# Prompt attention of a hybrid decoder step: scores contract over the 64 rows of their head, and the queries of both heads are split at once into a ring of eight places

## The chip, the cores and the metric

The kernel runs on one core of one Trainium2 chip. The metric is the device time of one execution in microseconds (us). Engines are called as in the profile: PE is TensorE (PEld its weight loads), DVE is VectorE, ACT is ScalarE, POOL is GpSimd, SP is SyncE, which issues the DMAs.

## What is computed

One decoder layer for a prompt of 512 tokens and for 64 sample tokens over a cache. The change touches the attention of the prompt alone. There are 8 heads of 64 channels, and each head has four sets of queries, keys and values: the forgetting attention (fox) and three dilated groups. Cut to that part, the reference is:

```python
s = jnp.einsum('bqhd,bkhd->bhqk', qb, k).astype(jnp.float32) * scale
s = s + cb[..., :, None] - c[..., None, :]
p, _ = softmax_stats(s, kpos[None, :] <= qpos[:, None])
out = jnp.einsum('bhqk,bkhd->bqhd', p.astype(v.dtype), v)
...
s = jnp.einsum('nbqhd,nbkhd->nbhqk', qb, kband).astype(jnp.float32) * (D ** -0.5)
p, lse = softmax_stats(s, valid[None, :, None])
o = jnp.einsum('nbhqk,nbkhd->nbqhd', p.astype(v.dtype), vband)
...
a = jax.nn.softmax(jnp.stack(lses, 0), axis=0)
merged = jnp.einsum('gbsh,gbshd->bshd', a, o)
```

A score is the inner product of a query and a key over the 64 channels of one head.

## The kernel before, in words

The program has four stages, one after the other: `project_tokens`, `attend_sample`, `attend_prompt` (from about 1075 us to 1262 us of the profile) and `finish`. The change lies in `attend_prompt`.

Heads come in four pairs `p`, two heads `hh` to a pair. In SBUF the 64 channels of head 0 of a pair lie on partitions 0 to 63 and those of head 1 on partitions 64 to 127, for queries (`q_raw`) and keys (`k_raw`) alike. A pair is cut into 32 chunks `i`: head `i // 16`, query tile `i // 4 % 4` of 128 queries, and set `SET_ORDER[i % 4]`. A chunk has one to four key tiles of 128.

Every fp32 product is made of three products of split numbers: a high part `hi`, which ACT makes by a copy to fp32r, and the remainder `lo`, which DVE or POOL makes by a subtraction. For a chunk, `score` (L1793, matmuls at L1808) issues `q_hi*k_hi`, `q_lo*k_hi` and `q_hi*k_lo` into one PSUM bank; the queries are the stationary operand, the keys stream. So that one head's scores don't take in the other head's channels, the matmul contracts over all 128 partitions and the split queries are kept once for each head, with zeros on the other head's partitions: `q_hi` and `q_lo` have the form [128, 2 heads, 4 sets, 512]. POOL writes the zeros once, ahead of the loop (L1623 to L1630).

After `score`, DVE adds bias or mask and takes the maximum (`keep`, L1755), ACT exponentiates (L1677), DVE inverts the sums (L1773), ACT or POOL scales (L1684, L1610), PE transposes the probabilities tile by tile (`turn`, L1820, one plain fp32 transpose for each key tile), ACT and DVE split them (L1691, L1778), and PE multiplies with the values (`weigh`, L1842, three products for each key tile).

The order of work is written out by `straight`: each engine walks over the steps `n` (32 to a pair, each stage over 16 steps a head), and a stage that is `behind` b treats chunk `n - b` in step n. So PE does in each step, in this order, the three score products of chunk n - 16, the transposes of chunk n - 24, and the three value products of one key tile of an earlier chunk. Each engine runs its own instructions in order and waits on semaphores of the others. PE scores chunk 0 of a pair in a step n with n % 32 = 16 counted from that pair's own start; since a pair is 32 steps long, the stretch of 16 steps in which PE scores head 0 of pair 1 to 3 is at the same time the one in which the split inputs of step places 16 to 31 are made.

The splitting of the inputs is placed in these steps by hand: `Q_AT = (7, 18)` are the steps within a pair from which on ACT splits the four sets of head 0 and of head 1 (L1654), one set a step; `K_AT = 12` the same for the keys of both heads at once (L1660); `V_AT` for the values (L1669). The `lo` parts follow one step later: for head 0 and for the keys on POOL (L1589, L1595), for head 1 on DVE (L1734). Step places 18 to 21 of a pair lie in PE's scoring of its head 0. The first pair's head 0 and keys are split ahead of the loop by ACT and DVE (L1645, L1647, L1724, L1726). PE waits for `q_split[hh]` and `k_split` in the first four chunks of a head (L1796 to L1804).

SP loads the queries of the next pair in two halves of 64 partitions (`load_query_half`, L857): head 0 as soon as head 0 of this pair is split, head 1 behind the keys and behind a wait for `q_split[1]` (L1569).

The few lines that matter:

```python
for n, (q, k) in enumerate(((q_hi, k_hi), (q_lo, k_hi), (q_hi, k_lo))):
    last = pe.matmul(s_ps[:, i % BANKS, 0:len(tiles) * P], q[:, hh, s, qt * P:(qt + 1) * P], k[:, k_slot(p, i % 4), cols], start=(n == 0), stop=(n == 2))
```

Of the kernel before, what the change touches and what calls it, by code (L numbers as in the profile page):

```python
# [1388 lines left out]
COPY_BEHIND = WEIGH_BEHIND + 3 * WEIGH_STEP + 1  # L1389
Q_AT, K_AT = (7, 18), 12  # L1390
K_RING, V_RING = 5, 6
V_AT = (27, 28, 35, 36)
# [23 lines left out]
def attend_prompt(nc, a, sem, ident, o_t, qk_raw, pair_in, o_all, w_raw, slab_loaded, lead):  # L1416

    with ExitStack() as ctx:
# [24 lines left out]
        w0_hi, w0_lo = lead[2], lead[3]  # L1443
        q_hi = sb("q_hi", [P, 2, SETS, SEQ], F32R)
        q_lo = sb("q_lo", [P, 2, SETS, SEQ], F32R)
        k_hi = sb("k_hi3", [P, K_RING, SEQ], F32R)
# [12 lines left out]
        sample_kept, lead_hi, lead_w = sem("sample_kept3"), sem("lead_hi3"), sem("lead_w3")  # L1459
        in_small, zeroed = sem("in_small3"), sem("q_zeroed3")  # L1460
# [3 lines left out]
        q_split_hi, q_split = ([sem(f"{n}{hh}") for hh in range(2)] for n in ("q_split_hi3", "q_split3"))  # L1464
        k_split_hi, k_split, v_split_hi, v_split, bias_done = (
# [51 lines left out]
        def pieces(p, j):  # L1517

            return SETS * p + j + 1

        def k_slot(p, j):

            return (SETS * p + j) % K_RING
# [10 lines left out]
        def _(sp):  # L1534
# [14 lines left out]
            for p in range(PAIRS):  # L1549
                more = p + 1 < PAIRS  # L1550
                if more:
                    if p:
                        sp.wait_ge(q_split[0], pieces(p, SETS - 1))
                    else:
                        sp.wait_ge(first_lo, 2 * SETS)
                    hold(sp)
                    load_query_half(sp, a, qk_raw, pair_in, p + 1, 0)
                if p:
                    done(sp, kept, at_chunk(p - 1, 28))
                    hold(sp)  # L1560
                    load_bias(p, 1)
                if more:
                    if p:
                        sp.wait_ge(k_split, pieces(p, SETS - 1))
                    else:
                        sp.wait_ge(first_lo, 2 * SETS)
                    hold(sp)
                    load_pair_keys(sp, a, qk_raw, pair_in, p + 1)
                    sp.wait_ge(q_split[1], pieces(p, SETS - 1))  # L1569
                    hold(sp)  # L1570
                    load_query_half(sp, a, qk_raw, pair_in, p + 1, 1)
                    done(sp, kept, at_chunk(p, 12))
# [9 lines left out]
        def _(gp):  # L1582
            def split_lo(p, i):
                first = isinstance(p, int) and p == 0
                j = i - Q_AT[0]
                if 0 <= j < SETS and not first:
                    s = SET_ORDER[j]
                    gp.wait_ge(q_split_hi[0], pieces(p, j))
                    gp.tensor_tensor(q_lo[0:64, 0, s], q_raw[0:64, s], q_hi[0:64, 0, s].bitcast(F32), ALU.subtract).then_inc(q_split[0], 1)  # L1589
                j = i - K_AT  # L1590
# [29 lines left out]

            for done_before in (k_split, q_split[0]):
                gp.sem_inc(done_before, SETS)
            for s in SET_ORDER:  # L1623
                for x in (q_hi, q_lo):
                    gp.memset(x[64:128, 0, s].bitcast(F32), 0.0).then_inc(zeroed, 1)
            gp.wait_ge(zeroed, 2 * SETS)
            gp.wait_ge(in_small, N_SMALL)
            mask_diagonal(0, 0)
            for x in (q_hi, q_lo):
                gp.memset(x[0:64, 1].bitcast(F32), 0.0).then_inc(zeroed, 1)  # L1630
            gp.tensor_copy(o_all[:, :, SEQ:N_TOK], o_t[:].rearrange("p k q n -> p (k q) n")).then_inc(sample_kept, 1)
# [3 lines left out]
        def _(act):  # L1635
            for done_before in (k_split_hi, q_split_hi[0]):
                act.sem_inc(done_before, SETS)
            act.sem_inc(o_copied, 2)

            def split_inputs(p, i):  # L1640
                first = isinstance(p, int) and p == 0
                if first and i < SETS:
                    s = SET_ORDER[i]
                    act.wait_ge(q_in[0], 16)
                    act.activation(q_hi[0:64, 0, s], q_raw[0:64, s], ACT.Copy).then_inc(first_hi, 1)  # L1645
                    act.wait_ge(k_in, 16)
                    act.activation(k_hi[:, k_slot(0, i)], k_raw[:, s], ACT.Copy).then_inc(first_hi, 1)  # L1647
                for hh in range(2):
                    j = i - Q_AT[hh]
                    if 0 <= j < SETS and not (first and hh == 0):  # L1650
                        s, rows = SET_ORDER[j], slice(64 * hh, 64 * hh + 64)
                        act.wait_ge(q_in[hh], 16 * (p + 1))
                        done(act, scored, at_chunk(p, 16 * hh + 12 + j) - CHUNKS)
                        act.activation(q_hi[rows, hh, s], q_raw[rows, s], ACT.Copy).then_inc(q_split_hi[hh], 1)  # L1654
                j = i - K_AT
# [63 lines left out]
        def _(ve):  # L1719
            ve.sem_inc(kept, CHUNKS)  # L1720
            ve.sem_inc(turned_lo, CHUNKS)
            for j, s in enumerate(SET_ORDER):
                ve.wait_ge(first_hi, 2 * j + 1)
                ve.tensor_tensor(q_lo[0:64, 0, s], q_raw[0:64, s], q_hi[0:64, 0, s].bitcast(F32), ALU.subtract).then_inc(first_lo, 1)  # L1724
                ve.wait_ge(first_hi, 2 * j + 2)
# [3 lines left out]
            def queries_lo(p, i):  # L1729
                j = i - Q_AT[1]  # L1730
                if 0 <= j < SETS:
                    s = SET_ORDER[j]
                    ve.wait_ge(q_split_hi[1], pieces(p, j))
                    ve.tensor_tensor(q_lo[64:128, 1, s], q_raw[64:128, s], q_hi[64:128, 1, s].bitcast(F32), ALU.subtract).then_inc(q_split[1], 1)  # L1734

# [54 lines left out]
        def _(pe):  # L1790
            pe.sem_inc(scored, CHUNKS)
            pe.sem_inc(turned, CHUNKS)
            def score(p, i):  # L1793
                hh, qt, s = chunk(i)
                tiles = tiles_of(i)
                if isinstance(p, int) and p == 0 and i < SETS:  # L1796
                    pe.wait_ge(first_lo, 2 * i + 2)
                    pe.wait_ge(zeroed, 2 * i + 2)
                elif i % 16 < SETS:
                    pe.wait_ge(q_split[hh], pieces(p, i % 16))  # L1800
                    if hh == 0:
                        pe.wait_ge(k_split, pieces(p, i))
                if isinstance(p, int) and p == 0 and i == 15:
                    pe.wait_ge(zeroed, 2 * SETS + 2)  # L1804
# [580 lines left out]
```

## Time and profile before

| | us |
|---|---|
| median of 3 runs | 1790.15 |
| lowest and highest of them | 1788.76, 1791.85 |
| the profiled execution, its own time | 1786.4 |
| its span, first to last instruction | 1784.6 |
| PE busy in the span | 1711.4 (96%) |
| DVE, ACT, POOL busy | 1090.8, 956.5, 873.7 |

The profile is of one execution. Its own time is 1.8 us more than its span (what lies around the instructions) and 3.75 us under the median of the runs. Matmul records are modelled and overlap, so the busy time of PE is no measure of how full it is; start-to-start distances are. A row of the timeline gives start, duration, engine, line, operation, tiles, the rows and columns of the weights (`64*128` is 64 rows by 128 columns) and the shape that streams, and in brackets an idle time ahead of it with what ended it.

### The profile page before, as it was taken

The page shows a single profiled execution, that of the slowest core. Times are in us where ns is not written, and L with a number is a line of the kernel's source. Part 1 is how long each engine was busy: PE and PEld are TensorE (multiplying, and loading weights), DVE is VectorE, ACT ScalarE, POOL GpSimd, SP SyncE. Part 2 cuts the span into 40 slices and gives each one's busy share as a digit, 9 for nine tenths or more (in the row PEclk, how much of TensorE's full clock was granted, in tenths as well). Part 3 has the DMA queues.
Part 4 walks back from the last instruction along what each step waited for, and adds up shares of the span by engine and source line. Part 5 has one row for each costly group of instructions (what it writes and reads, how often), then busy time and mean ns, then how long its engine had stood idle before and what let it go on. Part 6 is the DMA issues. An engine that isn't in the chain of part 4 may idle for free. (4 is left out here: it accounts for less than half of the span.)

```text
span 1784.6 us, 32336 instructions
## 1 busy us (share of the span) xinstructions
PE 1711.4 (96%) x10749; PEld 1526.5 (86%) x10749; DVE 1090.8 (61%) x2484; ACT 956.5 (54%) x1649; POOL 873.7 (49%) x508
## 2 busy tenths in 40 slices
PE   6999999999899999999999977999999999999998
PEld 5888888899878889888888956888998989899897
DVE  6746556422488888888888887888544524334251
ACT  5444344432368887878788877888414313122230
POOL 1615233300238878778788757775243333333332
PEclk9999999999999999999999998999999999999999
DMA  7376585643899999999999975330645566666662
GB/s 237 111 284 223 197 306 178 209 129 107 246 334 352 332 353 354 340 348 332 346 358 327 339 245 152 87 86 25 203 150 219 235 257 237 253 241 253 241 253 83
DMA packets 190955, 426.72 MB, mean 239 GB/s; under 512 B 24201, under 2 KB 85514, under 8 KB 189394
## 3 DMA queue, kind: packets, MB, share of 16 engines
q1 hardware_dynamic: 185330, 414.24, 66.2%
q10 hardware_dynamic: 2304, 8.39, 1.7%
q0 software_dynamic: 3168, 2.11, 0.5%
q8 instruction: 89, 1.46, 0.3%
q14 instruction: 64, 0.52, 0.1%
HBM read 392.36 MB, written 119.59 MB: 287 GB/s over the span
## 5 line engine op out<-in xcount | busy, mean ns | idle before, releaser
L1075 POOL TENSOR_TENSOR vv_lo<-v_raw,vv_hi 128x1024 fp32r<-128x1024 f32 x178 | 400.8, 2259 | 144.5 <-ACT vv_hi L1160 141.7
L1977 POOL TENSOR_TENSOR w_lo<-w_raw,w_hi 128x2048 fp32r<-128x2048 f32 x39 | 180.1, 4619 | 317.2 <-ACT w_hi L1991 317.2
L1152 ACT ACTIVATE kt_hi<-ktp 128x1024 fp32r<-128x1024 f32 (+1 forms) x192 | 186.3, 970 | 105.2 <-PE ktp L1342 104.4
L1179 DVE TENSOR_TENSOR kt_lo<-ktp,kt_hi 128x1024 fp32r<-128x1024 f32 (+1 forms) x192 | 221.0, 1151 | 4.9 <-ACT kt_hi L1152 3.1
L1356 PE MATMUL s_ps<-kt_hi,q_st 128*128 128x256 f32 (+3 forms) x768 | 204.9, 300 | 4.6 <-DVE mx_parts L1232 4.2
L1342 PE MATMUL ktp<-ident,k_raw 128*128 128x128 f32 x1440 | 191.6, 275 | 6.5 <-DVEq L1167 3.8
L1342 PEld LDWEIGHTS ktp<-ident,k_raw 128*128 128x128 f32 x1440 | 167.8, 142 | 32.0 <-issue 5.9
L705 PE MATMUL acc<-w_hi,xn_hi 128*128 128x512 f32 x480 | 192.2, 400 | 2.5 <-POOL w_lo L338 2.5
L1160 ACT ACTIVATE vv_hi<-v_raw 128x1024 fp32r<-128x1024 f32 (+1 forms) x192 | 191.5, 997 | 4.4 <-PE o_ps L1372 4.0
L1356 PE MATMUL s_ps<-kt_lo,q_st 128*128 128x256 f32 (+3 forms) x768 | 190.2, 281 | 0.0
L705 PE MATMUL acc<-w_lo,xn_hi 128*128 128x512 f32 x480 | 187.6, 391 | 0.0
L1991 ACT ACTIVATE w_hi<-w_raw 128x2048 fp32r<-128x2048 f32 x39 | 74.7, 1915 | 202.1 <-PE acc L2202 156.4
L350 POOL TENSOR_TENSOR k_raw<-k_raw,qk_raw 128x512 f32<-128x512 f32 x40 | 67.6, 1689 | 186.9 <-DVE k_raw L604 186.9
L2202 PE MATMUL acc<-w_hi,right_hi 128*128 128x512 f32 x400 | 155.8, 390 | 0.0
L2202 PE MATMUL acc<-w_lo,right_hi 128*128 128x512 f32 x400 | 155.6, 389 | 0.0
L1372 PE MATMUL o_ps<-vv_hi,pt 128*128 128x512 f32 x360 | 146.4, 407 | 6.9 <-POOL vv_lo L1075 3.9
L1356 PEld LDWEIGHTS s_ps<-kt_hi,q_st 128*128 128x128 f32 x768 | 145.7, 190 | 7.7 <-issue 7.3
L705 PE MATMUL acc<-w_hi,xn_lo 128*128 128x512 f32 x384 | 150.8, 393 | 0.0
L1356 PEld LDWEIGHTS s_ps<-kt_lo,q_st 128*128 128x128 f32 x768 | 146.0, 190 | 0.0
L2145 DVE TENSOR_TENSOR second<-first 128x576 f32<-128x576 f32 x32 | 87.2, 2727 | 93.5 <-ACT first L2052 85.8
L1372 PE MATMUL o_ps<-vv_lo,pt 128*128 128x512 f32 x360 | 141.9, 394 | 0.0
L479 DVE TENSOR_TENSOR w_lo<-w_raw,w_hi 128x2048 fp32r<-128x2048 f32 x31 | 75.3, 2429 | 103.3 <-ACT w_hi L371 103.3
(250 smaller groups left out, 4150.7 us busy)
## 6 DMA issues: line engine op xcount, KB each, us to landing
k_raw<-in_cache_fox_k SPq DMA_DIRECT2D x256, 256.0 KB, 6.1
v_raw<-in_cache_fox_v SPq DMA_DIRECT2D x256, 256.0 KB, 5.2
out_win_kv_sample<-in_cache_win_kv SPq DMA_DIRECT2D x32, 2040.0 KB, 9.5
w_raw<-in_w_in SPq DMA_DIRECT2D x32, 1024.0 KB, 5.8
k_raw<-in_cache_win_kv SPq DMA_DIRECT2D x40, 512.0 KB, 10.1
v_raw<-in_cache_win_kv SPq DMA_DIRECT2D x40, 512.0 KB, 10.4
w_raw<-in_w_up SPq DMA_DIRECT2D x16, 1024.0 KB, 5.3
w_raw<-in_w_down SPq DMA_DIRECT2D x16, 1024.0 KB, 5.1
```

Of the source, the lines that this page charges most:

```text
L479: ve.tensor_tensor(w_lo[:, slot, :], w_raw[:, slot, :], w_hi[:, slot, :].bitcast(F32), ALU.subtract).then_inc(slab_lo_done, 1)
L705: last = pe.matmul(acc[:, t, :], x[:, kk, t * P:t * P + P], w[:, k, :], start=(kk == 0 and i == 0), stop=(kk == KT - 1 and i == len(lots) ...
L1075: gp.tensor_tensor(vv_lo[:, slot, 0:tiles, :], v_raw[:, i % RAW_RING, 0:tiles, :], vv_hi[:, slot, 0:tiles, :].bitcast(F32), ALU.subtract). ...
L1152: act.activation(kt_hi[:, slot, :, 0:n], ktp[:, i % 2, :, 0:n], ACT.Copy).then_inc(k_hi, 1)
L1160: act.activation(vv_hi[:, slot, 0:tiles, :], v_raw[:, i % RAW_RING, 0:tiles, :], ACT.Copy).then_inc(v_hi, 1)
L1179: ve.tensor_tensor(kt_lo[:, slot, :, 0:n], ktp[:, i % 2, :, 0:n], kt_hi[:, slot, :, 0:n].bitcast(F32), ALU.subtract).then_inc(k_lo, 1)
L1342: last = pe.transpose(ktp[:, i % 2, q, n * P:(n + 1) * P], k_raw[:, i % RAW_RING, n, q * P:(q + 1) * P], ident[:])
L1356: last = pe.matmul(s_ps[:, i % S_RING, 0:wide], w, x, start=(n == 0), stop=(n == len(lots) - 1))
L1372: last = pe.matmul(o_ps[:], w, x, start=(group_first(i) and n == 0), stop=(group_last(i) and n == len(lots) - 1))
L1977: gp.tensor_tensor(w_lo[slot][:], w_raw[:, slot, :], w_hi[slot][:].bitcast(F32), ALU.subtract).then_inc(slab_lo_done, 1)
L2145: ve.tensor_tensor(second[:, f % 2, :], first[:, f % 2, :], first[:, f % 2, :], ALU.mult).then_inc(u_squared, 1)
L2202: last = pe.matmul(acc[:, (5 * c + t) % 8, :], x[:, kk, t * P:t * P + P], w[:, k, :], start=(kk == 0 and i == 0), stop=(kk == KT - 1 and i ...
```

## The change

The matmul of a score takes the 64 partitions of its head alone, of queries and keys. With that the zeros and the second copy of the split queries go: `q_hi` and `q_lo` become rings of eight places [128, 8, 512], one place for each set of two pairs, and both heads of a set are split by one instruction over 128 partitions, in steps 7 to 10 of a pair: `hi` on ACT, `lo` on DVE (nothing of it on POOL any more). SP issues both halves of the next pair's queries together, ahead of the bias and the keys. The instructions of PE keep their number and their columns.

```diff
-Q_AT, K_AT = (7, 18), 12
-K_RING, V_RING = 5, 6
+Q_AT, K_AT = 7, 12
+Q_RING, K_RING, V_RING = 8, 5, 6
...
-        q_hi = sb("q_hi", [P, 2, SETS, SEQ], F32R)
-        q_lo = sb("q_lo", [P, 2, SETS, SEQ], F32R)
+        q_hi = sb("q_hi", [P, Q_RING, SEQ], F32R)
+        q_lo = sb("q_lo", [P, Q_RING, SEQ], F32R)
...
+        def q_slot(p, j):
+
+            return (SETS * p + j) % Q_RING
...
                     if p:
-                        sp.wait_ge(q_split[0], pieces(p, SETS - 1))
+                        sp.wait_ge(q_split, pieces(p, SETS - 1))
...
-                    load_query_half(sp, a, qk_raw, pair_in, p + 1, 0)
+                    for hh in range(2):
+                        load_query_half(sp, a, qk_raw, pair_in, p + 1, hh)
...
                     load_pair_keys(sp, a, qk_raw, pair_in, p + 1)
-                    sp.wait_ge(q_split[1], pieces(p, SETS - 1))
-                    hold(sp)
-                    load_query_half(sp, a, qk_raw, pair_in, p + 1, 1)
...
-                j = i - Q_AT[0]
-                if 0 <= j < SETS and not first:
-                    s = SET_ORDER[j]
-                    gp.wait_ge(q_split_hi[0], pieces(p, j))
-                    gp.tensor_tensor(q_lo[0:64, 0, s], q_raw[0:64, s], q_hi[0:64, 0, s].bitcast(F32), ALU.subtract).then_inc(q_split[0], 1)
...
-            for s in SET_ORDER:
-                for x in (q_hi, q_lo):
-                    gp.memset(x[64:128, 0, s].bitcast(F32), 0.0).then_inc(zeroed, 1)
-            gp.wait_ge(zeroed, 2 * SETS)
...
-            for x in (q_hi, q_lo):
-                gp.memset(x[0:64, 1].bitcast(F32), 0.0).then_inc(zeroed, 1)
...
-                for hh in range(2):
-                    j = i - Q_AT[hh]
-                    if 0 <= j < SETS and not (first and hh == 0):
-                        s, rows = SET_ORDER[j], slice(64 * hh, 64 * hh + 64)
+                j = i - Q_AT
+                if 0 <= j < SETS and not first:
+                    for hh in range(2):
                         act.wait_ge(q_in[hh], 16 * (p + 1))
-                        done(act, scored, at_chunk(p, 16 * hh + 12 + j) - CHUNKS)
-                        act.activation(q_hi[rows, hh, s], q_raw[rows, s], ACT.Copy).then_inc(q_split_hi[hh], 1)
+                    done(act, scored, at_chunk(p - 2, 28 + j))
+                    act.activation(q_hi[:, q_slot(p, j)], q_raw[:, SET_ORDER[j]], ACT.Copy).then_inc(q_split_hi, 1)
...
-                j = i - Q_AT[1]
-                if 0 <= j < SETS:
-                    s = SET_ORDER[j]
-                    ve.wait_ge(q_split_hi[1], pieces(p, j))
-                    ve.tensor_tensor(q_lo[64:128, 1, s], q_raw[64:128, s], q_hi[64:128, 1, s].bitcast(F32), ALU.subtract).then_inc(q_split[1], 1)
+                j = i - Q_AT
+                if 0 <= j < SETS and not (isinstance(p, int) and p == 0):
+                    ve.wait_ge(q_split_hi, pieces(p, j))
+                    ve.tensor_tensor(q_lo[:, q_slot(p, j)], q_raw[:, SET_ORDER[j]], q_hi[:, q_slot(p, j)].bitcast(F32), ALU.subtract).then_inc(q_split, 1)
...
-                cols = slice(tiles[0] * P, (tiles[-1] + 1) * P)
+                cols, rows = slice(tiles[0] * P, (tiles[-1] + 1) * P), slice(64 * hh, 64 * hh + 64)
                 for n, (q, k) in enumerate(((q_hi, k_hi), (q_lo, k_hi), (q_hi, k_lo))):
-                    last = pe.matmul(s_ps[:, i % BANKS, 0:len(tiles) * P], q[:, hh, s, qt * P:(qt + 1) * P], k[:, k_slot(p, i % 4), cols], start=(n == 0), stop=(n == 2))
+                    last = pe.matmul(s_ps[:, i % BANKS, 0:len(tiles) * P], q[rows, q_slot(p, i % 4), qt * P:(qt + 1) * P], k[rows, k_slot(p, i % 4), cols], start=(n == 0), stop=(n == 2))
```

The first pair's splits ahead of the loop change in the same way (all 128 partitions, ACT waits for both halves of the queries), and PE's waits for `zeroed` go.

## Rows read from the trace of the kernel before

**Rows 1.** Windows of 16 steps: us, busy PE, PEld, DVE, ACT, POOL, PEclk, DMA, GB/s.
```profile
1077.70:1096.40 18.70, 14.72 (x60) 12.37 (x61) 15.27 (x61) 12.55 (x30) 13.40 (x13) 0.59 1.04 267
1096.40:1116.40 20.00, 17.62 (x119) 15.62 (x118) 16.64 (x75) 18.84 (x51) 17.87 (x14) 1.00 0.34 84
1116.40:1140.20 23.80, 20.82 (x135) 18.67 (x134) 20.27 (x76) 19.53 (x48) 14.90 (x11) 0.93 0.40 109
1140.20:1159.90 19.70, 18.93 (x135) 17.30 (x134) 15.36 (x70) 18.92 (x47) 16.32 (x13) 1.00 0.23 61
1159.90:1183.60 23.70, 20.99 (x135) 18.73 (x134) 20.10 (x76) 19.68 (x48) 14.72 (x11) 0.93 0.39 107
...
1203.30:1226.30 23.00, 19.90 (x135) 17.43 (x134) 19.78 (x76) 19.76 (x48) 14.63 (x11) 1.00 0.00 1
1226.30:1246.00 19.70, 18.93 (x135) 17.32 (x134) 15.56 (x72) 16.21 (x41) 9.38 (x7) 1.00 0.17 54
```

**Rows 2.** Timeline of PE: one step without a wait, and the next one's start.
```profile
1151.50 0.34 PE L1808 MATMUL s_ps<-k_hi,q_hi 128*128 128x384 f32 x1
...
1152.83 0.28 PE L1808 MATMUL s_ps<-k_hi,q_hi 128*128 128x256 f32 x1
```

**Rows 3.** Timeline of PE in the sample stage: without and with a 64-row block between.
```profile
586.40 0.40 PE L1372 MATMUL o_ps<-vv_lo,pt 128*128 128x512 f32 x1
586.63 1.03 PE L1342 MATMUL ktp<-ident,k_raw 128*128 128x128 f32 x8
...
597.30 0.39 PE L1372 MATMUL o_ps<-vv_lo,pt 128*128 128x512 f32 x1
597.62 0.46 PE L1334 MATMUL pt_ps<-ident,o_rows 64*128 64x64 f32 x4
598.01 1.09 PE L1342 MATMUL ktp<-ident,k_raw 128*128 128x128 f32 x8
```

**Rows 4.** Timeline of PE's weight loads (PEld) at the same two places.
```profile
586.40 1.03 PEld L1342 LDWEIGHTS ktp<-ident,k_raw 128*128 128x128 f32 x8
...
597.62 0.32 PEld L1334 LDWEIGHTS pt_ps<-ident,o_rows 64*128 64x128 f32 x4 [0.37 <-issue]
598.01 0.85 PEld L1342 LDWEIGHTS ktp<-ident,k_raw 128*128 128x128 f32 x8
```

**Rows 5.** Timeline of PE: fp32r products of 256 columns behind a 64-row block, and elsewhere.
```profile
477.99 0.39 PE L1356 MATMUL s_ps<-kt_hi,q_st 128*128 128x256 f32 x1
478.22 0.28 PE L1356 MATMUL s_ps<-kt_lo,q_st 128*128 128x256 f32 x1
...
585.11 0.28 PE L1356 MATMUL s_ps<-kt_lo,q_st 128*128 128x256 f32 x1
585.23 0.28 PE L1356 MATMUL s_ps<-kt_hi,q_st 128*128 128x256 f32 x1
```

**Rows 6.** Waits of PE from 1096 to 1246 us: us in total, times, longest.
```profile
PE s_ps L1808 <- POOL k_lo L1595: 2.9, 3, 1.1
```

**Rows 7.** Timeline of PE at the longest wait of the loop.
```profile
1126.99 0.60 PE L1842 MATMUL o_ps<-pt_hi,v_hi 128*128 128x512 f32 x1 [1.60 <-issue]
```

**Rows 8.** Groups of instructions by line in the stage: the splits of the queries.
```profile
L1654 ACT ACTIVATE q_hi<-qk_raw 64x512 fp32r<-64x512 f32 x28 | 17.4, 625 | 0.4
L1589 POOL TENSOR_TENSOR q_lo<-qk_raw,q_hi 64x512 fp32r<-64x512 f32 x12 | 15.3, 1288 | 0.9 <-ACT q_hi L1654 0.6
...
L1734 DVE TENSOR_TENSOR q_lo<-qk_raw,q_hi 64x512 fp32r<-64x512 f32 x16 | 15.0, 940 | 1.4 <-ACT q_hi L1654 0.8
...
L1724 DVE TENSOR_TENSOR q_lo<-qk_raw,q_hi 64x512 fp32r<-64x512 f32 x4 | 2.7, 679 | 1.9 <-ACT q_hi L1645 1.9
```

**Rows 9.** Timeline of POOL: the zeros and what follows, and a late split of keys.
```profile
1081.62 1.26 POOL L1614 TENSOR_TENSOR bias_diag<-bias,causal 128x512 f32<-128x512 f32 x1 [2.18 <-DMA masks<-in_c_masks]
...
1088.76 1.33 POOL L1610 TENSOR_TENSOR probs<-probs,r_den 128x384 f32<-128x384 f32 x1 [1.60 <-DVE r_den L1773]
...
1117.28 3.75 POOL L1595 TENSOR_TENSOR k_lo<-qk_raw,k_hi 128x512 fp32r<-128x512 f32 x3
```

More of the change, by code:

```diff
@@ L1459, in attend_prompt @@
         sample_kept, lead_hi, lead_w = sem("sample_kept3"), sem("lead_hi3"), sem("lead_w3")
-        in_small, zeroed = sem("in_small3"), sem("q_zeroed3")
+        in_small = sem("in_small3")
         first_hi, first_lo = sem("first_pair_hi3"), sem("first_pair_lo3")
@@ L1463, in attend_prompt @@
         bias_in = [sem(f"bias_in3{hh}") for hh in range(2)]
-        q_split_hi, q_split = ([sem(f"{n}{hh}") for hh in range(2)] for n in ("q_split_hi3", "q_split3"))
+        q_split_hi, q_split = sem("q_split_hi3"), sem("q_split3")
         k_split_hi, k_split, v_split_hi, v_split, bias_done = (
@@ L1619, in diagonals @@
                     mask_diagonal(p, i // 16)
-            for done_before in (k_split, q_split[0]):
+            for done_before in (k_split, q_split):
                 gp.sem_inc(done_before, SETS)
-            for s in SET_ORDER:
-                for x in (q_hi, q_lo):
-                    gp.memset(x[64:128, 0, s].bitcast(F32), 0.0).then_inc(zeroed, 1)
-            gp.wait_ge(zeroed, 2 * SETS)
             gp.wait_ge(in_small, N_SMALL)
             mask_diagonal(0, 0)
-            for x in (q_hi, q_lo):
-                gp.memset(x[0:64, 1].bitcast(F32), 0.0).then_inc(zeroed, 1)
             gp.tensor_copy(o_all[:, :, SEQ:N_TOK], o_t[:].rearrange("p k q n -> p (k q) n")).then_inc(sample_kept, 1)
@@ L1635, in _ @@
         def _(act):
-            for done_before in (k_split_hi, q_split_hi[0]):
+            for done_before in (k_split_hi, q_split_hi):
                 act.sem_inc(done_before, SETS)
@@ L1643, in split_inputs @@
                     s = SET_ORDER[i]
-                    act.wait_ge(q_in[0], 16)
-                    act.activation(q_hi[0:64, 0, s], q_raw[0:64, s], ACT.Copy).then_inc(first_hi, 1)
+                    for hh in range(2):
+                        act.wait_ge(q_in[hh], 16)
+                    act.activation(q_hi[:, q_slot(0, i)], q_raw[:, s], ACT.Copy).then_inc(first_hi, 1)
                     act.wait_ge(k_in, 16)
                     act.activation(k_hi[:, k_slot(0, i)], k_raw[:, s], ACT.Copy).then_inc(first_hi, 1)
-                for hh in range(2):
-                    j = i - Q_AT[hh]
-                    if 0 <= j < SETS and not (first and hh == 0):
-                        s, rows = SET_ORDER[j], slice(64 * hh, 64 * hh + 64)
+                j = i - Q_AT
+                if 0 <= j < SETS and not first:
+                    for hh in range(2):
                         act.wait_ge(q_in[hh], 16 * (p + 1))
-                        done(act, scored, at_chunk(p, 16 * hh + 12 + j) - CHUNKS)
-                        act.activation(q_hi[rows, hh, s], q_raw[rows, s], ACT.Copy).then_inc(q_split_hi[hh], 1)
+                    done(act, scored, at_chunk(p - 2, 28 + j))
+                    act.activation(q_hi[:, q_slot(p, j)], q_raw[:, SET_ORDER[j]], ACT.Copy).then_inc(q_split_hi, 1)
                 j = i - K_AT
@@ L1723, in _ @@
                 ve.wait_ge(first_hi, 2 * j + 1)
-                ve.tensor_tensor(q_lo[0:64, 0, s], q_raw[0:64, s], q_hi[0:64, 0, s].bitcast(F32), ALU.subtract).then_inc(first_lo, 1)
+                ve.tensor_tensor(q_lo[:, q_slot(0, j)], q_raw[:, s], q_hi[:, q_slot(0, j)].bitcast(F32), ALU.subtract).then_inc(first_lo, 1)
                 ve.wait_ge(first_hi, 2 * j + 2)
@@ L1797, in score @@
                     pe.wait_ge(first_lo, 2 * i + 2)
[L1798 to L1804, printed above, removed]
+                elif i < SETS:
+                    pe.wait_ge(q_split, pieces(p, i))
+                    pe.wait_ge(k_split, pieces(p, i))
                 done(pe, kept, at_chunk(p, i) - bank_before(i))
-                cols = slice(tiles[0] * P, (tiles[-1] + 1) * P)
+                cols, rows = slice(tiles[0] * P, (tiles[-1] + 1) * P), slice(64 * hh, 64 * hh + 64)
                 for n, (q, k) in enumerate(((q_hi, k_hi), (q_lo, k_hi), (q_hi, k_lo))):
-                    last = pe.matmul(s_ps[:, i % BANKS, 0:len(tiles) * P], q[:, hh, s, qt * P:(qt + 1) * P], k[:, k_slot(p, i % 4), cols], start=(n == 0), stop=(n == 2))
+                    last = pe.matmul(s_ps[:, i % BANKS, 0:len(tiles) * P], q[rows, q_slot(p, i % 4), qt * P:(qt + 1) * P], k[rows, k_slot(p, i % 4), cols], start=(n == 0), stop=(n == 2))
                 last.then_inc(scored, 1)
```

## The prediction

> **What bounds the kernel now.** I first cut the prompt stage into windows of 16 steps, the time in which PE scores one head [rows 1]. The reader is to see two kinds. Where PE scores head 1 of a pair (from 1140.20 to 1246.00, the three of them alike) a window takes 19.70 us and PE is busy for 18.93 of it. Where it scores head 0 of pairs 1 to 3, with the same PE instructions, it takes 23.80, 23.70 and 23.00 us; PE idles for about 3 us in each, and DVE and ACT are busy for some 20. So PE sets the pace but for places where it waits for the vector engines. Next I read PE's timeline inside a window [rows 2]: a step with six products and a transpose takes 1.33 us from start to start and shows no idle time. What lengthens such a step lengthens the stage.
>
> Then the waits. PE waits for the keys' low parts of POOL three times, 2.9 us in all [rows 6]; POOL does the last three of them, in one case, only at 1117.28 [rows 9], after it has split four sets of queries at 1.29 us each [rows 8]. The longest wait is 1.60 us ahead of a value product [rows 7], in the steps in which ACT and DVE split the queries of head 1.
>
> Last, I looked for what the change puts on PE and the stage before has not: products over 64 rows between products over 128. The sample stage has sixteen blocks of four 64-row transposes [rows 3, 4]. Without a block, the next product starts 0.23 us after one of 512 columns (586.40, 586.63) and its weights are loaded 0.23 us ahead of it. With a block, the first 64-row load starts 0.32 us after the product (597.30, 597.62), not ahead of it, and at the way out (598.01) load and product again start together.
>
> **The change, part by part.** *64-row products.* Their number and columns stay, so no product gets shorter: PE gains nothing here. What each chunk gains is an entry into 64 rows and a way out. Entry: 0.32 - 0.23 = 0.09 us of pause [rows 3]; then the first load, no longer hidden. For fp32r weights behind a 64-row block the first product keeps PE for 0.23 us, where the same product elsewhere has 0.12 [rows 5]: 0.11 us. Entry 0.20. Way out: normally the next product starts 0.17 us ahead of the modelled end of the last (586.80, 586.63), after the block 0.07 (598.08, 598.01), so some 0.09 again; and eight transposes take 1.09 instead of 1.03 us [rows 3] since their first load shows: 0.06. Together 0.35 us for each step. I could bound it between nothing (if PE does not pause for these) and 0.35; as transposes follow and fp32r weights go in, I take 0.35.
>
> Against the rows stands that two products over 64 rows could run side by side. The three products of a chunk lie on the same rows, and what PE does next to them uses all, so no row speaks for it here. The Trainium skill, page TensorEngine Tiling (Array Packing), states both sides: under Key Properties, that changing the tiling mode drains TensorE, with which the blocks of [rows 3] agree; under Theoretical Speedup, up to twice the speed for a contraction of 64 or fewer. By the latter alone the sum would lose half of three products of 0.12 us a step, 120 x 0.18 = 22 us, in place of the pauses; I keep the pauses.
>
> In the 96 steps from 1116.40 to 1246.00: 96 x 0.35 = +33.6 us.
>
> *Splits in one place.* ACT's 28 + 4 copies of queries at 0.625 us [rows 8] become 16. A split over 128 partitions costs what one over 64 does: POOL's three of keys took 3.75 us, 1.25 each [rows 9], against 1.29 for 64 partitions [rows 8]. In the windows of head 0 ACT loses four copies (2.5 us) and DVE four subtractions at 0.94 on average (3.8 us); in those of head 1 DVE gets four in POOL's place, where DVE is busy for only 15.4 of 19.70 [rows 1]. They cost 0.68 undisturbed (L1724) and 0.94 beside POOL's work; at 0.94 the window holds 19.2 us of DVE in at least 19.7, and it will be longer. So they are hidden, and POOL, freed of 5.2 us, makes its keys in time. What a window of head 0 has over one of head 1 is then the price of the splits and of the late keys: 4.1 + 4.0 + 3.3 = 11.4 us. Bounds: nothing of it, if ACT and DVE stay late for another reason, or all of it; I take all, since longer PE steps give both engines more time still. The 0.77 us in which PE idles in each window of head 1 should go for the same reason: 3 x 0.77 = 2.3. Stage so far: 33.6 - 11.4 - 2.3 = +19.9 us.
>
> *The first pair.* Steps 24 to 47 have score and transposes in turn as well: 24 x 0.35 = 8.4. PE idles for 2.4 us in the second of these windows (20.00 - 17.62), which hides as much. In the first, ACT and DVE lose four instructions each, 2.5 and 2.7 us, that stood among the first chunks; PE idles for 4.0 us there, mostly for other reasons (the wait for masks among them), and I take 1.5. Sum +4.5 us.
>
> *The zeros.* POOL's writes go. The first eight lay under the wait for the masks' DMA (2.18 us), the last two ahead of a wait of 1.60 us for DVE [rows 9]: nothing.
>
> *SP.* It loses one wait and issues head 1's half ahead of bias and keys. Both halves must land by step 7 of the next pair, over 20 us later; queued behind them is a bias load for a head still 16 steps off. The first pair's second half is issued in the stage before, as now. Nothing.
>
> Sum: 19.9 + 4.5 = +24.4 us. Against the profiled execution: 1786.4 + 24.4 = 1810.8. That execution lies 3.75 us under the median of the runs; on the median, 1790.15 + 24.4, some **1814 us**.
>
> **The rivals.** *A, faster: the pauses do not come.* The blocks of [rows 3] are plain fp32 transposes on rows 0 to 63; fp32r products, or rows 64 to 127, might be issued without a pause, or in the old 128-row form, and then the change does not do on PE what it says. What speaks for it: no such product is in the trace. Against: fp32r products behind a 64-row block show it too [rows 5]. Then 11.4 + 1.5 = 12.9 us come off: 1777 us. It turns faster where a step's two edges cost less than 12.9/120 = 0.11 us.
>
> *B, slower still: loads inside a 64-row chunk are not hidden either.* Each second and third product then waits 0.11 us: 120 x 0.22 = 26 us more, 1840 us. Against it: the four loads of a block start within 0.32 us, and the block is over 0.39 us after its start [rows 4], too short for loads and streams in turn. The Trainium skill, page TensorE: Matmul & The Clock Gate, section on row and column tiling, says that weight loads overlap matmuls in flight only where their row groups differ, which would give this rival; the loads ahead of products on the same 128 rows [rows 4] do not agree with it.
>
> *C, about the same: only one edge counts.* If the way in or the way out is hidden by the order of PE's queue, a step costs 0.18: 96 x 0.18 - 13.7 = +3.6, and the first pair about nothing: 1794 us. Against: both edges stand in the rows.
>
> **How the numbers follow.** The forecast has 0.77, A 0.11, C 0.06, B 0.06. The forecast's own range goes from 1802 (0.25 us a step, if the exposed fp32r load is half hidden: 12 us less) to 1832 (nothing of the 11.4 and 2.3 comes back, and the first pair pays in full: 42 us). To leave out no more than two in ten I let it reach to C, 1793, and up to 1833; A and B lie outside. Less than 0.2% (3.6 us) can't be told from no change here. Faster is A, 0.11; C is mostly within, 0.05 same; slower is the forecast, B and the rest of C, 0.84.
>
> **What would show it.** Right: score products of form `64*128`, no load of the first of them ahead of the product before it, steps without a wait about 0.35 us longer (1.33 becomes 1.68), the six windows near 25 us each and alike, no wait for POOL's keys. Wrong: steps still 1.33 us (A); second and third loads that do not start under the product before (B); windows of head 0 still 3 to 4 us longer than those of head 1 (the splits were not their price); a granted clock under 1.00 through the windows, which would add to all of this.

## The result and the profile after

The kernel after takes 1815.37 us (median of 4 runs), the kernel before beside it 1789.45 us: a ratio of 1.0139, interval 1.0126 to 1.0153. Forecast were 1814 on 1790.15, a ratio of 1.0133. One run of after (1852.4 us) and one of experiment e2 (1872.5 us) have a lower mean granted clock, 0.960 and 0.949, and stay out of the ratios; without its own, the median of after is 1815.04 us. The profiled execution of after has its own time of 1815.7 us and a span of 1813.9, 29.3 us over that of before. Of these, 23.7 lie between the first score and the end of the last step that scores: 168.29 us before (1077.73 to 1246.02), 191.99 after (1081.23 to 1273.22); 24.4 were forecast there. The stage starts 3.5 us later in this execution; the starts of other runs of the same front part lie between 1077.1 and 1083.2, so nothing shows that to be the change's. The 2.1 us that are left lie behind the stage and are not explained.

The windows of 16 steps of the kernel after, cut as those of before in [rows 1], columns as there:

```profile
1081.20:1104.15 22.95, 20.32 (x60) 13.55 (x60) 14.81 (x64) 12.14 (x31) 9.96 (x8) 0.50 0.89 237
1104.15:1132.10 27.95, 27.95 (x117) 19.50 (x116) 19.82 (x75) 19.08 (x46) 12.21 (x9) 0.73 0.27 69
1132.10:1155.50 23.40, 23.40 (x134) 17.26 (x134) 15.96 (x71) 16.65 (x42) 13.38 (x10) 1.00 0.26 77
1155.50:1179.15 23.65, 23.65 (x135) 17.31 (x134) 19.18 (x75) 19.86 (x48) 12.26 (x9) 1.00 0.33 84
...
1249.70:1273.20 23.50, 23.50 (x134) 17.29 (x134) 15.69 (x71) 16.41 (x41) 9.05 (x6) 1.00 0.14 46
```

Two things are to be seen. From 1132.10 on the six windows are alike, 23.40 to 23.65 us, and PE is busy for the whole of each: the pattern of long and short windows of [rows 1] is gone, and head 1 now takes longer than it did (23.65 for 19.70) while head 0 takes about as long as it did with its waits. The list of PE's waits from 1132 to 1273 us is empty. But the two windows of the first pair are much longer than before, 22.95 and 27.95 for 18.70 and 20.00, and their granted clock is 0.50 and 0.73.

PE's timeline of the kernel after at the step of [rows 2], and then its weight loads (start, duration, engine, line, operation, weights, what streams):

```profile
1144.47 0.28 PE L1828 MATMUL o_ps<-pt_lo,v_hi 128*128 128x256 f32 x1
1144.68 0.44 PE L1794 MATMUL s_ps<-k_hi,q_hi 64*128 64x384 f32 x1
1144.96 0.33 PE L1794 MATMUL s_ps<-k_hi,q_lo 64*128 64x384 f32 x1
1145.13 0.33 PE L1794 MATMUL s_ps<-k_lo,q_hi 64*128 64x384 f32 x1
1145.40 0.33 PE L1806 MATMUL t_ps<-ident,probs 128*128 128x128 f32 x1
1145.48 0.47 PE L1828 MATMUL o_ps<-pt_hi,v_hi 128*128 128x512 f32 x1
...
1146.35 0.38 PE L1794 MATMUL s_ps<-k_hi,q_hi 64*128 64x256 f32 x1
```

```profile
1144.68 0.18 PEld L1794 LDWEIGHTS s_ps<-k_hi,q_hi 64*128 64x128 f32 x1
1144.79 0.19 PEld L1794 LDWEIGHTS s_ps<-k_hi,q_lo 64*128 64x128 f32 x1
1144.96 0.18 PEld L1794 LDWEIGHTS s_ps<-k_lo,q_hi 64*128 64x128 f32 x1
1145.39 0.14 PEld L1806 LDWEIGHTS t_ps<-ident,probs 128*128 128x128 f32 x1 [0.25 <-issue]
```

The step takes 1.67 us (1144.68 to 1146.35) where it took 1.33. Both edges can be read off, and each has two parts. The first score starts 0.21 us after a product of 256 columns that normally holds the next one off for 0.12; its load starts with it, not ahead, and it keeps PE for 0.28 us where the second, of the same size, has 0.17. On the way out the transpose starts 0.27 us after the third score, not 0.17, and keeps PE for 0.08, against 0.02 in the same step of e1 below. Inside the chunk nothing is lost: the second load starts at 1144.79, under the first product.

The clock, in windows of the kernel after:

```profile
1112.00:1118.00 6.00, 6.00 (x21) 4.15 (x20) 3.19 (x14) 3.23 (x9) 4.40 (x4) 0.50 0.22 65
1118.00:1120.00 2.00, 2.00 (x10) 1.38 (x9) 0.59 (x3) 0.61 (x2) 0.00 (x0) 0.75 0.86 253
1120.00:1122.00 2.00, 2.00 (x11) 1.37 (x12) 1.94 (x8) 1.85 (x5) 0.00 (x0) 1.00 0.25 75
```

PE stays at the lower level (0.50, 1.2 GHz) until about 1119 us, 38 us after the first score, though it has been busy without a gap since about 1088. It goes to 2.4 GHz (1.00) some 3 us after the first value product of the stage, at 1115.82, which is over 128 rows. That these products bring the rise is not shown: in e2, e3 and e5 below PE stays at 0.50 with value products in its steps. Before, the rise lay near 1093 us, 15 us after the first score, in this window of that kernel:

```profile
1092.00:1094.00 2.00, 2.00 (x11) 1.74 (x10) 1.54 (x10) 1.25 (x5) 1.47 (x1) 0.74 1.02 288
```

To see what became of each step I took the starts of the first score of every chunk from PE's timeline, from one to the next, for the third pair (chunks 64 to 95 of 128; us, worked out from the rows' start times):

| chunk of the head | 0 | 1 | 2 | 3 | 4 | 5 | 6 | 7 | 8 | 9 | 10 | 11 | 12 | 13 | 14 | 15 | sum |
|---|---|---|---|---|---|---|---|---|---|---|---|---|---|---|---|---|---|
| before, head 0 | 2.04 | 1.24 | 1.24 | 0.99 | 1.14 | 1.12 | 3.39 | 2.49 | 1.65 | 1.33 | 1.00 | 1.15 | 1.27 | 1.44 | 0.93 | 1.28 | 23.70 |
| before, head 1 | 0.99 | 0.99 | 0.81 | 0.97 | 1.13 | 1.34 | 1.94 | 2.10 | 1.00 | 1.33 | 1.00 | 1.17 | 1.27 | 1.43 | 0.94 | 1.27 | 19.68 |
| after, head 0 | 1.30 | 1.32 | 1.13 | 1.24 | 1.42 | 1.42 | 1.61 | 1.84 | 1.33 | 1.67 | 1.34 | 1.51 | 1.62 | 1.79 | 1.28 | 1.61 | 23.43 |
| e1, head 0 | 2.50 | 1.24 | 1.24 | 1.00 | 1.13 | 1.13 | 1.32 | 1.48 | 0.99 | 1.34 | 1.00 | 1.17 | 1.26 | 1.44 | 0.93 | 1.28 | 20.45 |

The shortest time in each column of the kernels with 128-row scores adds up to 18.2 us: a window without any wait. Each step of after is 0.27 to 0.36 us over it, 0.33 on average. So before lost 1.5 us in each window of head 1 and 5.5 in the one of head 0, and after loses next to nothing. Not all of the 5.5 is waiting. Behind the wait of chunk 6, PE of before works at 1.2 GHz for some 3.5 us, in the windows of head 0 of the second and the third pair (the 0.93 in [rows 1]). What chunks 7 and 8 have over the shortest times, 1.0 and 0.7 us, is this clock. Two windows of before behind these waits:

```profile
1126.99:1131.00 4.01, 4.01 (x14) 3.46 (x15) 3.88 (x14) 2.48 (x7) 2.52 (x2) 0.57 0.00 0
1171.40:1175.20 3.80, 3.80 (x17) 3.25 (x15) 3.66 (x12) 1.69 (x5) 2.53 (x2) 0.55 0.20 24
```

### The profile page after: what moved, and what is told of

It reads as the page before. It is cut to its first block and busy times, and to the rows that moved or that the text cites. A ratio compares the mean times of both kernels' runs of the same rounds, so it can differ in the third digit from the quotient of the medians.

```text
span 1813.9 us, 32262 instructions
## 1 busy us (share of the span) xinstructions
PE 1755.8 (97%) x10749; PEld 1533.7 (85%) x10749; DVE 1089.2 (60%) x2480; ACT 949.7 (52%) x1633; POOL 849.9 (47%) x486
```

## The experiments

**e1: scores over all 128 partitions.** The change with its new splits and loads, without its 64-row products.

```diff
-cols, rows = slice(tiles[0] * P, (tiles[-1] + 1) * P), slice(64 * hh, 64 * hh + 64)
+cols, rows = slice(tiles[0] * P, (tiles[-1] + 1) * P), slice(0, P)
```

> The changed kernel with one edit: a score contracts over all 128 partitions, so it sums the products of both heads (other numbers, the same work). Theory, that the loss lies in the edges of the 64-row products: the step of six products and a transpose goes from 1.67 back to 1.33 us, the clock rises as early as in the kernel before, and what the moved splits give stays, about 13 us: 1777 us. Rival, that the loss lies in the ring, in the place of the splits or in DVE's added work: 1810 to 1815 us.

Measured: 1777.02 us (1776.14 to 1781.23), before 1789.03, ratio 0.9942 [0.9921, 0.9964]. Two windows of it (head 0, head 1 of the second pair), the step of [rows 2] and one line of PE's waits from 1110 to 1240 us (total, times, longest):

```profile
1113.04:1133.45 20.41, 18.95 (x133) 17.45 (x134) 16.51 (x73) 16.93 (x44) 14.72 (x11) 1.00 0.40 107
1133.45:1153.74 20.29, 19.11 (x136) 17.30 (x134) 18.04 (x73) 18.91 (x46) 10.86 (x9) 1.00 0.28 75
```

```profile
1125.05 0.33 PE L1794 MATMUL s_ps<-k_hi,q_hi 128*128 128x384 f32 x1
...
1125.58 0.27 PE L1806 MATMUL t_ps<-ident,probs 128*128 128x128 f32 x1
1125.60 0.48 PE L1828 MATMUL o_ps<-pt_hi,v_hi 128*128 128x512 f32 x1
...
1126.38 0.28 PE L1794 MATMUL s_ps<-k_hi,q_hi 128*128 128x256 f32 x1
```

```profile
PE s_ps L1794 <- POOL k_lo L1592: 3.8, 3, 1.3
```

The step is back at 1.33 us, so its whole lengthening is due to the rows. The rest of the change is a gain: windows of head 0 fall to 20.4 us, the stage to 157.5 from 168.3. But the wait for POOL's keys is still there, 3.8 us instead of the 2.9 of [rows 6]: the gain came from elsewhere, and the table shows where, at chunks 6 to 8 of head 0 (7.53 us before, 3.79 here), the place of [rows 7]; the granted clock of these windows is 1.00, where before has 0.93 in two. Two windows of head 1 got 0.6 longer. DVE makes the queries' low parts of head 0 as well here (18.0 us busy), and e4, which has that move alone, has the same 0.6 (20.3 for 19.7 us).

**e2 and e2b: 64 rows alone.** The kernel before, whose copies with zeros and splits stay, with 64-row scores; the second is the same kernel once more.

```diff
-... q[:, hh, s, qt * P:(qt + 1) * P], k[:, k_slot(p, i % 4), cols], ...
+... q[64 * hh:64 * hh + 64, hh, s, qt * P:(qt + 1) * P], k[64 * hh:64 * hh + 64, k_slot(p, i % 4), cols], ...
```

> The kernel before with one edit: a score contracts over the 64 rows of its head; zeros, copies and the places of all splits stay. Theory: the edges cost the same 0.35 us a step, but the longer steps give ACT and DVE the time that their splits want, so that most of the waits go even here: 1812 to 1820 us. Rival, that the 11 us of the windows of head 0 come back only by moving the splits: 1826 us or more.

> The kernel before with the 64-row contraction alone, once more, for windows at the higher clock. Theory: steps lengthened by the same edges leave ACT and DVE time for the splits where they were, so that the windows of head 0 are within 1.5 us of those of head 1 (some 23.5 to 25 us each), and the whole is 3 to 8 us over the changed kernel: 1818 to 1823 us. Rival, that only moving the splits removes their price: windows of head 0 of 27 us, 1827 us or more.

Measured: 1829.96 us for e2 (1821.15 over the three runs of the ratio, 1819.85 to 1838.77), ratio 1.0212 [1.0156, 1.0267], and 1820.51 us for e2b (1815.95 to 1839.52), ratio 1.0206 [1.0139, 1.0273]. Four windows of e2b, the first pair's and the second's:

```profile
1080.64:1105.56 24.92, 21.44 (x60) 13.81 (x60) 17.45 (x68) 14.50 (x35) 15.77 (x14) 0.50 0.92 220
1105.56:1137.37 31.81, 31.81 (x116) 21.96 (x115) 16.87 (x71) 19.13 (x46) 17.22 (x13) 0.62 0.22 58
1137.37:1161.83 24.46, 23.89 (x134) 17.35 (x133) 19.29 (x75) 19.30 (x46) 13.83 (x10) 1.00 0.29 76
1161.83:1185.48 23.65, 23.65 (x134) 17.30 (x133) 16.31 (x71) 19.73 (x48) 17.21 (x13) 1.00 0.30 76
```

The rows alone cost more than the whole change does. And though ACT, DVE and POOL still have every split where it was, a window of head 0 is now only 0.8 us over one of head 1, not 4, and its granted clock is 1.00: slower steps of PE give the other engines the time that they lacked. With 64-row scores, the new place of the splits is worth 0.8 to 1.0 us in a window of head 0 and not 4. The first pair is 5.9 us longer than in after (56.73 for 50.84); its clock is low until about 1129 us.

The profiled execution of e2, the same kernel, stays at the low clock far longer:

```profile
1080.35:1246.00 165.65, 162.15 (x517) 117.18 (x517) 84.20 (x323) 86.99 (x199) 71.12 (x54) 0.50 0.30 76
1246.00:1350.00 104.00, 99.59 (x563) 75.33 (x563) 71.19 (x265) 78.21 (x172) 49.27 (x34) 0.98 0.10 29
```

From 1120 to 1240 us PE has no gap in it, and transposes and value products over 128 rows stand in its steps. So how long PE stays at 1.2 GHz is not fixed by the kernel.

**e3: half as many edges.** PE does the scores of two steps, then the transposes and value products of both.

```diff
-straight(PAIRS, CHUNKS, (SCORE_BEHIND, score), (TURN_BEHIND, turn), *(weigh(kt) for kt in range(Q_TILES)))
+in_twos(PAIRS, CHUNKS, (SCORE_BEHIND, score), (TURN_BEHIND, turn), *(weigh(kt) for kt in range(Q_TILES)))
+def in_twos(runs, length, *stages):
+    for n in range(0, runs * length + max(behind for behind, _ in stages), 2):
+        for group in (stages[:1], stages[1:]):
+            for m in (n, n + 1):
+                for behind, stage in group:
...
```

> The changed kernel with PE's order of work changed: the scores of two steps stand together, then the transposes and value products of both, so there are half as many ways into and out of 64 rows. Theory, that the edges cost and not the products: 60 x 0.35 = 21 us come off where PE sets the pace, less what new waits take: 1795 to 1800 us. Rival, that products over 64 rows are slower in themselves: 1813 to 1817 us.

Measured: 1813.31 us (1809.4 to 1818.12), ratio 1.0138 [1.011, 1.0166]: no gain over after, against the expectation. The time is the one that the rival gave; the rows are not. PE's timeline of e3 at the step before [rows 2] and that step, and windows of 8 us:

```profile
1190.34 0.44 PE L1805 MATMUL s_ps<-k_hi,q_hi 64*128 64x384 f32 x1
...
1190.97 0.34 PE L1805 MATMUL s_ps<-k_hi,q_hi 64*128 64x384 f32 x1
...
1193.04 0.38 PE L1805 MATMUL s_ps<-k_hi,q_hi 64*128 64x256 f32 x1
```

```profile
1122.00:1130.00 8.00, 6.50 (x39) 5.48 (x38) 5.50 (x25) 5.85 (x14) 6.46 (x5) 0.86 0.74 164
1130.00:1138.00 8.00, 8.00 (x36) 7.32 (x36) 3.87 (x18) 4.10 (x10) 2.74 (x2) 0.50 0.43 133
...
1226.00:1234.00 8.00, 8.00 (x40) 7.32 (x39) 3.78 (x18) 4.23 (x10) 4.00 (x3) 0.55 0.00 0
```

The two steps take 2.70 us; after has 3.01 for them and 1.33 + 1.00 is the pair without edges. So the edges did halve, by the rows. What stands against the gain are stretches at 1.2 GHz, two of about 15 us in the loop, each behind a wait of 1.5 us for POOL's keys; a third such wait, at 1178 us, has none behind it. Some 30 us at half the clock cost some 15, an estimate, and the waits for POOL's keys, 4.5 us in all, are new against after. Why the clock falls there is read from the order of these rows, not tested.

**e4: is it POOL?** The kernel before; only head 0's low parts go from POOL to DVE.

```diff
...
-    gp.tensor_tensor(q_lo[0:64, 0, s], q_raw[0:64, s], q_hi[0:64, 0, s].bitcast(F32), ALU.subtract).then_inc(q_split[0], 1)
...
+    ve.tensor_tensor(q_lo[0:64, 0, s], q_raw[0:64, s], q_hi[0:64, 0, s].bitcast(F32), ALU.subtract).then_inc(q_split[0], 1)
```

> The kernel before with one edit: the low parts of head 0's queries are made by DVE in the same steps, not by POOL; contraction over 128 rows stays. Theory: POOL's keys are in time, the three waits for them and the 0.7 us behind each go, the splits of head 1 stay where they are: 4 to 6 us less, 1785 us. Rival, that ACT is what is late there: no change, 1790 us.

Measured: 1790.14 us, ratio 1.0004 [0.9992, 1.0016]: nothing. PE's wait for the keys of POOL, of e4 from 1100 to 1250 us, is as long as in e1 though POOL has no queries left:

```profile
PE s_ps L1808 <- POOL k_lo L1590: 3.8, 3, 1.3
```

So POOL's queries were not what made its keys late.

**e5: the first pair over 128 rows.** The change, but the first pair sums over both heads' channels.

```diff
-..., slice(64 * hh, 64 * hh + 64)
+..., slice(64 * hh, 64 * hh + 64) if p else slice(0, P)
```

> The changed kernel with one edit: in the first pair a score contracts over all 128 partitions (it sums both heads' products there), in the other three over 64. Theory, that 64-row work ahead of the rise is what holds PE at 1.2 GHz in the first pair: the granted clock is at 1.00 from about 1092 us on as in the kernel before, the first pair takes some 36 us in place of 50.8, the six later windows stay at 23.4 us each: 1801 to 1804 us. Rival, that the clock stays low there for another reason (the shorter start with fewer splits): 1813 to 1816 us.

Measured: 1807.22 us (1799.33 to 1811.61), above the 1801 to 1804 expected; ratio 1.0096 [1.0072, 1.0119], of after 1.0139. Its first pair and the next two windows:

```profile
1083.24:1099.44 16.20, 13.00 (x61) 11.71 (x61) 12.54 (x57) 10.18 (x26) 7.46 (x7) 0.62 1.07 270
1099.44:1120.30 20.86, 17.87 (x118) 15.59 (x117) 19.35 (x79) 18.79 (x50) 12.72 (x10) 1.00 0.42 127
1120.30:1152.29 31.99, 30.84 (x133) 23.47 (x133) 17.52 (x73) 17.66 (x44) 15.12 (x11) 0.73 0.25 68
1152.29:1175.94 23.65, 23.65 (x135) 17.30 (x134) 19.17 (x75) 19.87 (x48) 12.25 (x9) 1.00 0.33 84
```

The first pair takes 37.06 us where after takes 50.84, and its clock is full from the second window on. In the profiled execution, of 1811.6 us, 8.6 us go back at once in the first window of 64-row scores: behind a wait of 1.15 us for POOL's keys PE works at 1.2 GHz for some 17 us, with value products in its steps, and the clock of the window is 0.73. In e1 the same window has such a wait too, at 1.00. So 64-row scores cost the clock in another place too, once.

**e6: everything over 64 rows.** To take away the edges and leave the 64 rows: all products of the loop contract over partitions 0 to 63, each transpose is two of 64 columns, and half of every sum is left out.

```diff
-cols, rows = slice(tiles[0] * P, (tiles[-1] + 1) * P), slice(64 * hh, 64 * hh + 64)
+cols, rows = slice(tiles[0] * P, (tiles[-1] + 1) * P), slice(0, 64)
-last = pe.transpose(t_ps[:, i % BANKS, n * P:(n + 1) * P], probs[...], ident[:])
+for r in (0, 64):
+    last = pe.transpose(t_ps[:, i % BANKS, n * P + r:n * P + r + 64], probs[0:64, ...], ident[0:64, 0:64])
-... v[:, v_slot(p, w), kt, :], x[:, at + kt * P:at + end * P], ...
+... v[0:64, v_slot(p, w), kt, :], x[0:64, at + kt * P:at + end * P], ...
```

> The changed kernel with no edge left in the loop: scores of both heads, transposes (two of 64 columns for one of 128) and value products all contract over partitions 0 to 63, so half of the sums is left out and the transposes are of half the rows; number and columns of the products stay. Theory, that only the way into and out of 64 rows costs: the step of six products and a transpose takes some 1.35 us where the clock is at 2.4 GHz. Rival, that a 64-row product or its load is slower in itself: 1.67 us or more. Of the clock: if the pauses at the edges hold it low, it rises by 1092 us as with 128 rows and the time is 1777 to 1783 us; if 64-row work does, it stays at 1.2 GHz through most of the stage and the time is 1815 us or far more.

Measured: 1896.63 us (1893.58 to 1898.48), ratio 1.0607 [1.0589, 1.0624]. The whole stage in one window, and the step of [rows 2]:

```profile
1090.00:1365.00 275.00, 275.00 (x1320) 255.60 (x1319) 144.38 (x558) 148.49 (x340) 95.78 (x67) 0.50 0.17 48
```

```profile
1153.03 0.52 PE L1794 MATMUL s_ps<-k_hi,q_hi 64*128 64x384 f32 x1
1153.35 0.52 PE L1794 MATMUL s_ps<-k_hi,q_lo 64*128 64x384 f32 x1
...
1155.59 0.41 PE L1794 MATMUL s_ps<-k_hi,q_hi 64*128 64x256 f32 x1
```

PE is busy for 275 of 275 us and the granted clock stays at 0.50. The products start 0.32 us apart, 384 columns at 1.2 GHz, the first like the second: no edge. The step takes 2.56 us; half of that, 1.28, is an estimate of its time at 2.4 GHz. So without edges 64 rows are no slower than 128 at the same clock. Chunks 3 to 7 of the first pair, scores alone and all at 1.2 GHz, say the same: 3.34 us from first score to first score in after, 3.33 in e1. What the 64-row work of e6 lacks is the clock.

**e7: no change of rows at all, another place.** The kernel before with the splits of head 1's queries six steps later.

```diff
-Q_AT, K_AT = (7, 18), 12
+Q_AT, K_AT = (7, 24), 12
```

> The kernel before with one number changed: head 1's queries are split from step place 24 of a pair on, not 18. Theory, that what the windows of head 0 have over those of head 1 is the splits of head 1 standing in the same steps as ACT's and DVE's other work: the 1.6 us wait goes and some 2 to 3 us come off each of three windows, 1781 to 1785 us. Rival, that the splits only fill time that the engines would be late in anyway, or that they are as bad in the later steps: 1788 to 1791 us.

Measured: 1785.86 us, ratio 0.9997 [0.9988, 1.0006]; the gain did not come. The long wait went, as expected (chunk 6 of head 0 in the third pair takes 1.32 us, not 3.39), but another came at chunk 14 (2.12 for 0.93). By its windows head 0 lost 1.5 to 2.1 us a window (21.6 to 21.9 us), but head 1 took 0.6 more in each and the first pair some 1 us more; that leaves some 3 us of gain in the stage, and the interval of the runs allows 2 at most.

**e8: the pairs of e3, on different rows.** The six score products of two steps alternate: one chunk on partitions 0 to 63, the other on 64 to 127. Half of the chunks so take the other head's channels.

```diff
+cols, rows = slice(tiles[0] * P, (tiles[-1] + 1) * P), slice(64 * (c % 2), 64 * (c % 2) + 64)
...
+for n in range(3):
+    for lot in lots:
+        last = pe.matmul(*lot[n], start=(n == 0), stop=(n == 2))
```

> PE's order as in the run with two steps together, and the six score products of two chunks take turns, one chunk on partitions 0 to 63, the other on 64 to 127 (so half of the chunks take the other head's channels; the work is the same). Theory, that two products on different rows run side by side: the six products of a pair of chunks take about the time of three, 0.35 us instead of 0.7 for 256 columns, some 25 us less than with two steps together: 1785 to 1795 us, if the clock does not fall more often. Rival, that they run one after the other here too: 1810 to 1816 us.

Measured: 1792.92 us (10 runs, 1789.7 to 1797.47), ratio 1.003 [1.0017, 1.0042]; e3, with the same pairs of steps, but each chunk's products in a row and on the rows of its head, has 1.0138. Much of the difference can be clock: by the granted clock of the stage (0.90 of 175 us, 0.83 of 196), e8 has some 35 us at 1.2 GHz and e3 some 67, and 32 us at half the clock cost up to 16, an estimate. Against that e8 waits more, 14.2 us for DVE's maxima. So it is the rows that show products side by side, not the time. PE's timeline of e8 (each row is two products):

```profile
1193.21 0.39 PE L1814 MATMUL s_ps<-k_hi,q_hi 64*128 64x256 f32 x2
1193.43 0.28 PE L1814 MATMUL s_ps<-k_hi,q_lo 64*128 64x256 f32 x2
1193.55 0.28 PE L1814 MATMUL s_ps<-k_lo,q_hi 64*128 64x256 f32 x2
```

Two products of 256 columns start every 0.12 us, the time that [rows 5] show for one. Products over different rows do run side by side, then; in the change the neighbours of a 64-row product never lie on other rows.

## Why the prediction was right in the sum, and where it missed

**The edges: right.** 0.35 us a step were forecast from 0.09 + 0.11 + 0.09 + 0.06; the step of [rows 2] shows 0.09, 0.11, 0.10 and 0.06, and the mean over 16 steps is 0.33. e1 shows that nothing else in the change lengthens a step, e3 that the cost goes with the number of edges, e6 that it is gone without them. But 0.11, the first load's term, was not in the rows that it was read from. [rows 5] set a first product behind a 64-row block, 0.23 us, against a later one, 0.12. A first product behind a 128-row transpose has 0.20 in the same trace of before:

```profile
584.67 0.36 PE L1356 MATMUL s_ps<-kt_hi,q_st 128*128 128x256 f32 x1
584.87 0.28 PE L1356 MATMUL s_ps<-kt_lo,q_st 128*128 128x256 f32 x1
```

So 0.03 of it was the block's there, and that the term came out is luck: a first score stands behind a value product, where e1 shows no such pause (1125.05 to 1125.22, 0.17 us as for the others), so the whole load shows as new. In 96 steps 0.33 make 31.7 us, for the 33.6 forecast. The Trainium skill, page TensorEngine Tiling (Array Packing), section Key Properties, says that a change of tiling mode drains TensorE; the pauses of the step agree.

**What comes back: the step that failed in its size.** "11.4 + 2.3" were to go, and the 96 steps were to be 19.9 us longer. They are 11.5 us longer (129.66 us before, 1116.36 to 1246.02; 141.15 after, 1132.07 to 1273.22), so 31.7 - 11.5 = 20.2 came back, and the six windows, forecast near 25 us, take 23.4 to 23.65. The table has it: 1.5 us in each of three windows of head 1, for which the step took PE's idle time of 0.77; and of head 0's windows everything over 18.2, not over 19.7. Some 3.4 us of that are the two falls of the clock, which [rows 1] show as 0.93 and the prediction read as splits and late keys. I read waits from PE's busy time, which is modelled and covers short waits; the starts of steps without a wait would have given the size.

**Why it comes back: a part of the cause failed.** "POOL, freed of 5.2 us, makes its keys in time": e4 frees POOL and nothing moves, and e1 waits for the keys as before. The other two parts are each enough by themselves. The move of the splits alone is a gain: e1 takes 10.8 us off the stage, 8.1 of them in the 96 steps (121.55 us for 129.66), and its windows of head 0 are within 0.8 us of those of head 1. "Longer PE steps give both engines more time still" was a half-sentence of the forecast, but alone it does as much: e2b moves no split, and all but 0.8 us a window of the excess goes. So most of what the move brings would have been had anyway in this change; which of the two does it there can't be told.

**The first pair: the second step that failed.** "+4.5 us"; measured +12.2 (38.6 us before, 50.84 after). What was missing is the clock. A granted clock under 1.00 stood among the things that would make the forecast wrong; no term had it. With 128 rows the clock rises some 10 us after the first score in e1, at about 1087 us, and some 12 after it in e5, whose pair takes 37.06; with 64 rows it stays at 0.50 until 1119, and in e6 64-row work alone has 0.50 for a whole stage. The rows alone cost 14.9 us of the pair (35.96 in e1, 50.84 in after), and 13.2 of them in the 16 steps from chunk 8 on (16.86 and 30.04), nearly all of which after does at 1.2 GHz and e1 at 2.4. Edges at the full clock would be 16 x 0.33 = 5.3 us of these 13.2, so some 8 us come with the clock, an estimate. The splits' new place gives back 2.7 (38.63 before, 35.96 in e1).

The two misses have opposite signs, 8.4 us too much in the loop and 7.7 too little in the first pair. That the sum agrees to 0.7 us is luck in that measure.

**Zeros and SP at nothing:** no run contradicts it. e1 has both edits, and from 1110 to 1240 us PE waits for no query or key load in it.

**The rivals.** A (no pauses, 1777) did not come. e1 is that case, at 1777.02, and A's sum is near: 12.0 us less than before, for 12.9. It is made up otherwise: 8.1 us and not 11.4 in the 96 steps, 2.7 and not 1.5 in the first pair, and the keys' wait stays. B (loads not hidden inside a chunk) is out: the load at 1144.79 starts under the product of 1144.68 on the same rows. The Trainium skill, page TensorE: Matmul & The Clock Gate, says in Part 3 that loads overlap products only where the row groups differ; these two rows don't agree with it. C (one edge) is out: both edges are in the step. The rule of the Trainium skill, page TensorEngine Tiling (Array Packing), section Theoretical Speedup, up to twice the speed, which I weighed against the pauses, does nothing in the change (the products of a chunk start 0.28 and 0.17 us apart) and agrees with e8, two products in the 0.12 us of one.

**Open.** Why the clock rises so late, or not at all, under 64-row work. Part 1 of TensorE: Matmul & The Clock Gate in the Trainium skill ties the clock to how busy PE is; by that, e6 with PE busy throughout, as the profile counts it, would have the full clock, and its rows, at 0.50 for 275 us, don't agree. e2 stays at 0.50 for 166 us with 64-row scores alone, and e2b, the same kernel, for 49. Whether it is rows or anything else that goes with them was not tried. Why e7 gave nothing is only read from its windows.

## What to carry to other kernels

Before letting some products contract over fewer rows than their neighbours, count the changes between the two kinds, and look in a trace for the price of one: zeros that keep every product at 128 rows cost PE nothing here, and 64 rows can gain only where products on different rows stand side by side, which in e8 came to about the time of before (1.003). When a change lengthens the steps of the engine that sets the pace, the waits of that engine can go by that alone (e2b); size them as the difference to the same step without a wait, not by idle time. And look at the granted clock of the stretch in which the new kind of work stands nearly alone.

## What the runs showed that was not expected

64-row products leave PE at 1.2 GHz although the profile shows it always busy: the whole stage of e6 (1896.6 us in all), some 22 us longer in after than before at the start of the stage, and stretches of about 15 us in e3 and e5. Before falls to 1.2 GHz too, behind two of its waits of 1.6 us, but is back at 2.4 GHz some 3.5 us later. And an order that halves the edges (e3) gave no time at all, as such stretches stand against it.
